# One layer of a two-branch mixer: unit order, load order, ring places and PSUM use of the mixing stage changed

### Which function is being tuned?

```python
def step(carry, blk):                  # mLSTM, chunks of 128 tokens
    C, n, m = carry
    ...
    s = jnp.einsum('bhtd,bhsd->bhts', qb, kb) * dmat
    num = jnp.einsum('bhts,bhsv->bhtv', s, vb) + w_inter[..., None] * jnp.einsum('bhvd,bhtd->bhtv', C, qb)
    den = jnp.sum(s, axis=-1) + w_inter * jnp.einsum('bhd,bhtd->bht', n, qb)
    h = num / jnp.maximum(jnp.abs(den), jnp.exp(-m_t))[..., None]
    ...
    C_new = w_prev[..., None, None] * C + jnp.einsum('bhs,bhsv,bhsd->bhvd', w_s, vb, kb)
    ...
def sparse_attend(q, k_sel, v_sel, valid):   # prompt: queries in blocks of 128; sample: 256 gathered keys per token
    s = jnp.einsum('btngd,btknd->btngk', q, k_sel) * (B_HD ** -0.5)
    s = jnp.where(valid[:, :, None, None, :], s, -jnp.inf)
    p = jax.nn.softmax(s, axis=-1)
    return jnp.einsum('btngk,btknd->btngd', p, v_sel)
```

### Which lines change?

- The first unit is block 9 of head 0; the others keep their order. Keys and values of head 1 are loaded behind the last user of each group of head 0.
- Queries and masks have semaphores of their own: TensorE waits for queries only, VectorE for masks. The wait for the two last index blocks' masks stands before the first unit that needs them. The operands of the second mLSTM tile are loaded before the values of the attention.
- Ring places at the two edges are preferred among equals.
- A sample token's scores (C) go into a slot instead of the bank `pb` and come three heads behind its key transposes (K) instead of one.
- All pieces of a head's scores come ahead of the mLSTM's and the sample's products of that head, instead of the first alone.
- The mLSTM's state products (M2) leave PSUM by VectorE instead of ScalarE.
- The decay rows lie in memory block by block.

```diff
@@ transposed_projection_phase
-            sp.dma_start(d["g_scr"][0], gg).then_inc(gate_stored, 16)
+            sp.dma_start(d["g_scr"].rearrange("n (h q) -> h n q", h=AH), gg[:, :].rearrange("h (n q) -> h n q", q=P)).then_inc(gate_stored, 16)
@@
-MIX_UNITS = [(0, i) for i in range(NB - 1, -1, -1)] + [(1, i) for i in range(NB) if i != NB // 2] + [(1, NB // 2)]
+MIX_UNITS = [(0, 9)] + [(0, i) for i in range(NB - 1, -1, -1) if i != 9] + [(1, i) for i in range(NB) if i != NB // 2] + [(1, NB // 2)]
@@ ring_places
-        place = min((lo for lo in edges if 0 <= lo <= RING_COLS - size), key=lambda lo: (last_shared(lo), lo))
+        place = min((lo for lo in edges if 0 <= lo <= RING_COLS - size), key=lambda lo: (last_shared(lo), 0 < lo < RING_COLS - size, lo))
@@ sample_events
-        at[step + 2 * r], at[step + 2 * r + 1] = ("K", r), ("C", r)
-    step += 2 * SR
+        at[step + 2 * r], at[step + 2 * r + 3] = ("K", r), ("C", r)
+    step += 2 * SR + 2
@@ mixing_events
-            events.append(("S", n, 0))
+            events += [("S", n, q) for q in range(key_pieces(n))]
             events += memory.get(n, [])
             if n in sample:
                 events.append(sample[n])
-            events += [("S", n, q) for q in range(1, key_pieces(n))]
@@ prompt_mixing_phase, sync: order of the first loads
-            for done, count in mask_stored:
+            late_masks = min(u for u, (_, i) in enumerate(MIX_UNITS) if i in index_blocks()[-2:])
+            for done, count in mask_stored[:-1]:
                 sp.wait_ge(done, count)
...
             load_mask(1)
+            load_first_memory(1)
             for g in range(KEY_GROUPS):
                 load_values(0, g)
-            load_first_memory(1)
@@ tensor
-                        pe.wait_ge(a_loaded[p], 32 * (u // 2 + 1))
+                        pe.wait_ge(queries_loaded[p], 16 * (u // 2 + 1))
@@ tensor, K
-                        pe.wait_ge(s_added, i)
+                        pe.wait_ge(s_kT, i)
@@ tensor, C
+                    s = take_slot(e)
                     for kv in range(KV):
-                        ins = mm(pb[:, kv * TOPK:(kv + 1) * TOPK], qw[p][:, kv, lo:lo + P], skT[p][:, kv, :], start=True, stop=True)
-                    ins.then_inc(s_score, 1)
+                        ins = mm(s[:, kv * TOPK:(kv + 1) * TOPK], qw[p][:, kv, lo:lo + P], skT[p][:, kv, :], start=True, stop=True)
+                    ins.then_inc(slot_mm, 1)
@@ scalar (taken out)
-                elif kind == "M2":
...
-                    nc.scalar.activation(inter[:, hh, :], slot[:, s, 0:DV1], ACT.Copy, scale=c["wi"][:, i, hh:hh + 1]
-                                         ).then_inc(slot_free[s], 1)
@@ vector
-                        dve.wait_ge(a_loaded[u % 2], 32 * (u // 2 + 1))
+                        dve.wait_ge(mask_loaded[u % 2], 16 * (u // 2 + 1))
@@ vector, C
-                    nc.vector.tensor_tensor(sx[:, :, 0:TOPK], bank, other, ALU.add).then_inc(s_added, 1)
+                    nc.vector.tensor_tensor(sx[:, :, 0:TOPK], bank, other, ALU.add).then_inc(slot_free[s], 1)
@@ vector (new)
+                elif kind == "M2":
...
+                    nc.vector.tensor_scalar(inter[:, hh, :], slot[:, s, 0:DV1], c["wi"][:, i, hh:hh + 1], None, ALU.mult
+                                            ).then_inc(slot_free[s], 1)
```

More of the change, by code:

```diff
@@ L1470, in numbered, with key_group_users @@
 def numbered(events):
-    return {k: n for n, k in enumerate(e for e in events if e[0] in ("S", "M1", "MT", "M2", "M3", "M4", "L"))}
+    return {k: n for n, k in enumerate(e for e in events if e[0] in ("S", "C", "M1", "MT", "M2", "M3", "M4", "L"))}
+def key_group_users(kv, g):
+    return [u for u, (k, i) in enumerate(MIX_UNITS) if k == kv and i // KEY_GROUP >= g]
 def prompt_mixing_phase(nc, c, d, first, load_first, inputs, load_inputs, load_memory, early):
@@ L1538, in prompt_mixing_phase @@
         par_loaded, sg_loaded, constant = sem("par_loaded"), sem("sample_gates_loaded"), sem("constant")
-        qk_loaded, v_loaded, g_loaded, a_loaded = ([sem(f"{n}_loaded{p}") for p in range(2)] for n in ("memory_qk", "memory_v", "decay", "a"))
+        qk_loaded, v_loaded, g_loaded, queries_loaded, mask_loaded = (
+            [sem(f"{n}_loaded{p}") for p in range(2)] for n in ("memory_qk", "memory_v", "decay", "queries", "mask"))
         slot_mm, slot_free = sem("slot_mm"), [sem(f"slot_free{x}") for x in range(SLOTS)]
@@ L1549, in prompt_mixing_phase @@
         s_loaded, s_zero, gathered = sem("sample_loaded"), sem("sample_zero"), [sem(f"gathered{x}") for x in range(KS)]
-        s_window, s_turned, s_kT, s_score, s_added = (
-            sem("sample_" + n) for n in ("window", "turned", "kT", "score", "added"))
+        s_window, s_turned, s_kT = (sem("sample_" + n) for n in ("window", "turned", "kT"))
         sv = Steps(sem("sample_vector"), "qa", "pick", "new", "max", "nmax", "rsum", "norm0", "norm1", "xT0", "xT1")
@@ L1596, in load_decay @@
                 return
-            rows = slice(i * P, (i + 1) * P)
-            eng.dma_start(gb[i % 2][:, :, :], d["g_scr"][0:1, :, rows].to_broadcast([P, AH, P])).then_inc(g_loaded[i % 2], 16)
+            eng.dma_start(gb[i % 2][:, :, :].rearrange("p h q -> p (h q)"), d["g_scr"][i:i + 1, :].to_broadcast([P, AH * P])
+                          ).then_inc(g_loaded[i % 2], 16)
         def store_oT(eng, u):
@@ L1638, in load_queries @@
                 src = d["qt"][lo:lo + GQ, :, rows].rearrange("t p q -> p t q") if i else d["first"][:, lo:lo + GQ, :]
-                sp.dma_start(bq[p], src).then_inc(a_loaded[p], 16)
+                sp.dma_start(bq[p], src).then_inc(queries_loaded[p], 16)
             def load_mask(u):
                 p, i = u % 2, MIX_UNITS[u][1]
-                sp.dma_start(mk[p][:, 0:(i + 1) * P], d["mask"][i, :, 0:(i + 1) * P]).then_inc(a_loaded[p], 16)
+                if u == late_masks:
+                    done, count = mask_stored[-1]
+                    sp.wait_ge(done, count)
+                sp.dma_start(mk[p][:, 0:(i + 1) * P], d["mask"][i, :, 0:(i + 1) * P]).then_inc(mask_loaded[p], 16)
             def load_keys(kv, g):
@@ L1684, in _ @@
                     u = e[1] // GQ
[L1685 to L1688, removed]
+                    for g in range(KEY_GROUPS):
+                        if u == key_group_users(0, g)[-1]:
+                            after_slot(sp, e)
+                            load_keys(1, g)
                     if u + 2 < UNITS_OF_MIX:
@@ L1693, in _ @@
                     load_memory_part(e[1], e[2])
-                elif e[0] == "O" and MIX_UNITS[e[1]][0] == 0 and MIX_UNITS[e[1]][1] % KEY_GROUP == 0:
-                    sp.wait_ge(o_mm, e[1] + 1)
-                    load_values(1, MIX_UNITS[e[1]][1] // KEY_GROUP)
+                elif e[0] == "O":
+                    for g in range(KEY_GROUPS):
+                        if e[1] == key_group_users(0, g)[-1]:
+                            sp.wait_ge(o_mm, e[1] + 1)
+                            load_values(1, g)
                 elif e == ("U", 1):
@@ L1825, in _ @@
                     lo = P - 4 - 4 * i
+                    s = take_slot(e)
                     for kv in range(KV):
-                        ins = mm(pb[:, kv * TOPK:(kv + 1) * TOPK], qw[p][:, kv, lo:lo + P], skT[p][:, kv, :], start=True, stop=True)
-                    ins.then_inc(s_score, 1)
+                        ins = mm(s[:, kv * TOPK:(kv + 1) * TOPK], qw[p][:, kv, lo:lo + P], skT[p][:, kv, :], start=True, stop=True)
+                    ins.then_inc(slot_mm, 1)
                 elif kind == "W" and i == 0:
-                    pe.wait_ge(s_added, SR)
+                    after_slot(pe, ("C", SR - 1))
                     pe.wait_ge(sv.sem, sv["qa"])
@@ L1933, in _ @@
                     if i >= 2:
-                        act.wait_ge(s_score, i - 1)
+                        slot_filled(act, ("C", i - 2))
                     nc.scalar.copy(skT[p], pb[:, :].rearrange("p (k s) -> p k s", k=KV)).then_inc(s_kT, 1)
@@ L1997, in window @@
                 if r >= 2:
-                    dve.wait_ge(s_score, r - 1)
+                    slot_filled(dve, ("C", r - 2))
                 nc.vector.tensor_copy(qw[r % 2][:, :, P - 4:P], sq[:, :, r].rearrange("p (k g) -> p k g", k=KV)
@@ L2052, in _ @@
                 elif kind == "C":
-                    dve.wait_ge(s_score, i + 1)
-                    bank = pb[:, :].rearrange("p (k s) -> p k s", k=KV)
+                    s = slot_filled(dve, e)
+                    bank = slot[:, s, :].rearrange("p (k s) -> p k s", k=KV)
                     other = sx[:, :, 0:TOPK] if i else c["sbias"][:, 0:TOPK].unsqueeze(1).to_broadcast([P, KV, TOPK])
                     if i:
-                        dve.wait_ge(s_added, i)
-                    nc.vector.tensor_tensor(sx[:, :, 0:TOPK], bank, other, ALU.add).then_inc(s_added, 1)
+                        after_slot(dve, ("C", i - 1))
```

(13 more changed lines are left out.)

### Where does the old version spend its time?

One profiled execution on the slowest core, in us unless ns is written; L12 is line 12 of the kernel. 1 busy time (PEld: TensorE's weight loads), 2 busy tenths in 40 slices (PEclk: granted clock), 3 DMA queues, 4 the chain that ended last, 5 costly groups with the idle time before them and its releaser, 6 DMA issues. The chain is left out here.

```text
span 4014.2 us, 56322 instructions
## 1 busy us (share of the span) xinstructions
PE 3786.2 (94%) x21590; PEld 2355.0 (59%) x21590; DVE 2993.3 (75%) x4154; ACT 1412.6 (35%) x2401; POOL 1669.3 (42%) x1529
## 2 busy tenths in 40 slices
PE   7899999999999999999998788989877999999999
PEld 4555555564456566666665466766555788854444
DVE  5589989689999999999996566666565577653333
ACT  5411211155334423433421456676543322111111
POOL 0000045459686656655654011244103666552111
PEclk9999999999999999999999899989987999999999
DMA  5312222420112121212111523464333755531111
GB/s 221 91 60 64 67 87 86 145 92 36 61 60 72 46 71 65 70 63 72 65 66 70 120 71 96 114 180 127 87 100 97 220 171 169 170 128 69 40 53 46
DMA packets 309154, 380.01 MB, mean 95 GB/s; under 512 B 74795, under 2 KB 234883, under 8 KB 305686
## 3 DMA queue, kind: packets, MB, share of 16 engines
q1 hardware_dynamic: 268490, 260.48, 22.1%
q0 software_dynamic: 19664, 86.31, 6.0%
q10 hardware_dynamic: 20736, 29.66, 2.3%
HBM read 245.79 MB, written 129.28 MB: 93 GB/s over the span
## 5 line engine op out<-in xcount | busy, mean ns | idle before, releaser
L1315 DVE MAX8 best<-score 128x8 f32<-128x384 f32 (+13 forms) x448 | 639.7, 1428 | 24.6 <-POOL score L1283 9.7
L1317 DVE MATCH_REPLACE8 score<-best,score 128x384 f32<-128x384 f32 (+13 forms) x448 | 631.1, 1409 | 0.0
L1805 PE MATMUL mix_po<-mix_ring,mix_v 32*128 32x128 f32 x8704 | 272.0, 282 | 63.4 <-DVE mix_ring L2042 39.2
L1792 PE MATMUL mix_slot<-mix_kT,early 128*128 128x512 f32 (+3 forms) x640 | 280.0, 560 | 43.2 <-ACT sm_C L1970 14.8
L1805 PEld LDWEIGHTS mix_po<-mix_ring,mix_v 32*128 32x128 f32 x8704 | 264.1, 197 | 78.9 <-DVE mix_ring L2042 41.2
L1072 PE MATMUL pr<-xnT,w_row 128*128 128x347 f32 (+1 forms) x960 | 298.8, 458 | 0.0
L396 PE MATMUL pg<-xnT,wt 128*128 128x416 f32 x800 | 283.1, 517 | 0.0
L1224 POOL TENSOR_TENSOR kT<-kT 128x347 f32<-128x347 f32 (+1 forms) x240 | 193.8, 807 | 212.0 <-ACT kT L1142 205.0
L1072 PEld LDWEIGHTS pr<-xnT,w_row 128*128 128x128 f32 x960 | 180.7, 190 | 106.6 <-issue 11.7
L1142 ACT COPY kT<-pr 128x347 f32<-128x347 f32 (+1 forms) x240 | 106.5, 445 | 352.4 <-PE pr L1072 342.2
L396 PEld LDWEIGHTS pg<-xnT,wt 128*128 128x128 f32 x800 | 153.2, 192 | 128.3 <-issue 128.2
(11 more groups left out here) (626 smaller groups left out, 7932.7 us busy)
## 6 DMA issues: line engine op xcount, KB each, us to landing
gt_scr<-kT SPq DMA_DIRECT2D x40, 694.0 KB, 3.3
out_gm<-gt_scr ACTq DMA_DIRECT2D x32, 520.0 KB, 4.8
gt_scr<-kT SPq DMA_DIRECT2D x20, 692.0 KB, 4.1
wt<-in_w_in SPq DMA_DIRECT2D x22, 512.0 KB, 4.1
w0a<-in_w_in SPq DMA_DIRECT2D x11, 1024.0 KB, 6.5
w_row<-in_w_in SPq DMA_DIRECT2D x10, 1024.0 KB, 6.6
qt_scr<-kT POOLq DMA_DIRECT2D x8, 1040.0 KB, 4.3
early<-ybt_scr SPq DMA_DIRECT2D x4, 2080.0 KB, 9.5
```

Of the source, the lines that this page charges most:

```text
L1315: nc.vector.max(best[:, :], sc).then_inc(top_step, 1)
L1317: nc.vector.match_replace(sc, best[:, :], sc, TAKEN).then_inc(top_step, 1)
L1792: mm(s[:, 0:width], bq[p][:, hh, :], kT[:, lo:lo + width], start=True, stop=True).then_inc(slot_mm, 1)
L1805: ins = mm(po[:, a, 0:GQ * BLK], v[rows, b, :], at[rows, :, BLK * b:BLK * b + BLK], start=b == 0, stop=b == blocks - 1)
```

### How long did it take before?

| | before |
|---|---|
| median of 3 runs | 4016.35 us (4014.8 to 4022.76) |
| profiled execution, its own time | 4015.9 us |
| its span in the profile | 4014.2 us |
| granted TensorE clock, mean | 0.968 of full |
| PE busy | 3786.2 us (94%) |
| DVE busy | 2993.3 us (75%) |
| ACT busy | 1412.6 us (35%) |
| mixing phase, first load to last value product | 2198.8 to 3047.4 us |

### Faster or slower?

Faster: a run takes 2.2% less time than it did.

The changed kernel takes 3928.48 us (median of 4 runs, 3924.58 to 3934.59) against 4017.47 us for the kernel before with a fourth run added: ratio 0.9778, 95% interval 0.9761 to 0.9795, or 89 us less. The profiled execution took 3924.58 us, its span is 3922.9 us.

The account below looks back on a forecast made before the run. TensorE was taken to set the mixing phase's pace, its waits being what could be won: together about 43 us, less 13 us for VectorE's added load, so 30 us remain: 3986 us, range 3966 to 4006.

Parts of the forecast that it names:

- Nothing outside that phase is touched but one small store.: Scope claim: only TensorE's mixing phase changes, apart from one small store, for which no gain was counted.
- The other long waits for transposes, the rest of 39.2 us, I leave as they are.: TensorE's remaining long transpose waits in the mixing phase were taken as unchanged, with no gain counted.
- Sample scores: Mixing phase: three heads of distance and an own bank remove about 20 of 22.3 us waiting for ScalarE's copy.
- State products: Mixing phase: VectorE evicting in TensorE's order ends about 10 of 14.8 us that score products waited for ScalarE's slots.
- The opening: Mixing phase's start: smaller mask saves about 4 us, second memory tile's operands 5.6, block 9's narrower transposes some 4.
- Against it: 13 us taken back: 64 evictions load VectorE, and memory products behind all score pieces wait for it to empty slots.
- the pace setter: Strongest contrary case: VectorE sets the pace, 77 us more waiting against 43 won, 4050 us; chance of slower 0.07.
- the 64 evictions: Part of the 13 us loss: 26.5 us of ScalarE's evictions now load VectorE, already carrying 155.5 us of transposes.
- the other reason given, the order of products: Part of the 13 us loss: memory products behind all score pieces find three full slots and wait for VectorE.

### Why was the prediction wrong?

The prediction said 3986 us, 30 us less, with a range down to 3966. Measured were 3928.48 us, 89 us less. Its direction held; two steps failed, each a gain put at nothing, and they are the larger part of what was measured.

- **"Nothing outside that phase is touched but one small store."** That store decides how each mLSTM tile's decay rows lie in memory, and so how their load runs in the mixing phase. This is the main cause, worth 40 to 44 us of the 89 (37 to 41 by the ratios). With the old layout put back in the changed kernel the time rose from 3928 to 3973 us; with the new layout added to the kernel before plus edge places it fell from 4004 to 3964. The load of 256 KB takes 10.4 us to land from four runs 8 KB apart and 5.4 us from one row. While it crawls, TensorE stops within its value products for up to 6.6 us, and the products behind such a stop run at a lower clock (175 of them took 7.88 us instead of 5.19). The trace before had the sign: stops of 24.3 us with no releaser, 6.2 us the longest, which the prediction passed over. Four of them (6.19, 5.41, 2.70 and 5.82 us, together 20.1) ended 1.5 to 3.2 us after a decay load had landed.
- **"The other long waits for transposes, the rest of 39.2 us, I leave as they are."** Two of them were 12.4 and 13.6 us, at the products of blocks 12 and 14 of head 1. The unit ahead of each had held part of its ring columns, so that unit's products came ahead of its scores and its transposes could not run early. Preferring the edges ends both: with that alone on the kernel before, waits for transposes fell from 39.2 to 13.2 us and the time by 18 us (20 by the ratio); 12 us of the 26 came back as longer stops without releaser. The order of units had to be followed through the ring's rule, and the prediction did not do that.
- **Sample scores, 20 us for three heads of distance and a bank of their own** (it is one of the three shared slots). The waits of 22.3 us vanished as said. But with the old form put back in the changed kernel only 14.8 us of them returned and the time rose by 13 us, 10 by the ratios: the term was too large by 7 to 10 us.
- **State products, 10 us for their move to VectorE.** The waits for ScalarE's slots, 14.8 us, did vanish, but not by the move: with ScalarE evicting again in the changed kernel TensorE had no wait for these evictions either, and the ratio was the same 0.9778. The move itself is worth nothing that was measured.
- **The opening, 14 us (4 for the mask, 5.6 for the second tile's operands, 4 for the first value product).** The mask's 12.6 us became 10.0 us for keys: 2.6 us, where 4 were forecast. The 5.6 us for the second tile's operands ended, and the first value product waits 8.2 us instead of 12.2, as said. That is 12 us of listed waits. What block nine first is worth alone was not run.
- **Against it, 13 us.** TensorE's listed waits for VectorE's slots and for the decayed products rose by 14 us (before 10.1, 3.7, 0.4 and 0.4; after 12.3, 6.5, 4.6, 2.2, 1.5, 0.9, 0.4 and 0.3). VectorE did not become the pace setter. The size was met, but by luck as far as the reason was the 64 evictions: with these back on ScalarE the same waits were 29.6 us, against 28.7 with them on VectorE. What fits is the other reason given, the order of products: 12.3 us of them are 34 waits of the mLSTM's products behind the score pieces.

Beside the waits, 10.4 us came from shorter busy time at a higher clock (granted 0.97 instead of 0.93), for which the sum had no term.

Ring places and layout together, on the kernel before, gave 54 of the 89 us. Putting the sample scores back cost 13 us. The remaining 22 or so lie with the order of products, the first loads, block nine and how these act together, and were not separated.

That the stops are waits for late instruction loads is borne out by their timing. The traces of the kernel before, the changed kernel and the six others hold 60 stops of more than 0.8 us within the value products that nothing in the profile releases. Every one ends 2.18 to 2.71 us after the start of a 16 KB packet on the instruction queue (queue 8), and such a packet took 0.88 to 1.33 us; the phase has only about 85 packets of that queue. The stop in block 11 of head 1 falls at the same instruction in three kernels: the changed one, that with a gap behind each head's decay row, and that with the old layout. It lasts 0.85, 1.67 and 6.61 us there, and the decay load takes 5.4, 5.8 and 10.4 us to land (median). In the longest the packet starts at 2862.66 us, 4.4 us after TensorE stopped and just ahead of the landing of the decay load (2863.1); in the changed kernel it starts 1.3 us before TensorE stops. So the packet comes late and is not itself slow. Why it comes late is not shown, nor does the trace tell for which engine a packet is. Nor is the decay load behind every stop: two of the changed kernel, 1.90 and 2.23 us, end over 30 us after the last such load had landed.

The Trainium skill, "Runtime: NRT & Kernel Launch", section "Instruction fetch mechanics", says that each sequencer fetches its stream by a DMA queue of its own in 16 KiB blocks, at a cost "mostly hidden"; the profile agrees on the size, as queue 8 moved 1.36 MB in 83 packets in this phase, but here the cost was not hidden.

### What carries over to other kernels?

Idle time of TensorE with no releaser inside a long run of small products is worth a look at the DMA queues, the instruction queue among them, a few microseconds earlier: a small load whose source lies badly can cost more than any listed wait. Treat a changed layout as a change to its readers, wherever they are. Where a program places units by a rule, run the rule for both orders before pricing a wait: a gain can be an ordering that is no longer forced.

### What did the runs show of the hardware?

- The decay load, spread over 128 partitions, took 10.4 us to land when its four 512-byte runs lay 8 KB apart, 5.8 us when they lay 576 bytes apart, and 5.4 us as one row of 2 KB. The mLSTM's value loads, issued behind it, moved with it: 10.1, 5.2 and 5.0 us in the median. Why the distance costs that much was not settled. The Trainium skill, "DMA: Bandwidth & Descriptors", section "Latency and other measured facts", tells of rates halved at row pitches of 4 MiB and more and infers that lock-stepped streams meet in one memory channel; the pitch here is 8 KB, so no run here bears that out.
- A stop of 6.61 us left TensorE at a granted clock of 0.72 for the 10 us behind it, the mean of a stretch at 1.2 GHz, which had begun during the stop, and one at 2.4 GHz; after a stop of 0.85 us the same products ran as fast as those ahead of it (5.19 us for 175, against 6.18 us for 209).
- The stops depend on what else runs at the moment: moving ring places alone, which changes no transfer's size or source, made them 36.6 us instead of 24.3.
- After a late instruction packet TensorE resumed 1.21 to 1.61 us after the packet was done, in all 60 stops of more than 0.8 us in eight traces.
